# Feature-major tokens from a second layout in memory, in place of transposes, in one step of a hybrid decoder layer

**Trace summary.** The page is one execution under the profiler, slowest core; times in us unless marked ns, Lnnn a source line. Parts: engine busy times, 40 slices in busy tenths (PEclk is TensorE's granted clock), DMA queues, the critical chain, the costliest instruction groups (busy, mean ns, idle before and its releaser), DMA issues.

```text
span 356.0 us, 6728 instructions; the slowest of 8 cores (342.2 to 356.0 us)
## 1 busy us (share of the span) xinstructions
PE 329.4 (93%) x2681; PEld 284.8 (80%) x2681; DVE 183.9 (52%) x386; ACT 152.7 (43%) x335; POOL 105.1 (30%) x88
## 2 busy tenths in 40 slices
PE   0779998899999999998969999999999999999996
PEld 0759877786679988987759987978877788899996
DVE  1734788972443877654514664125354544453364
ACT  3546865543444566553323422222453244264430
POOL 0072144443054776454630045266300000000000
PEclk9988999999998999999989999699999999999999
DMA  7871122400156799978992026065600000622101
GB/s 176 265 244 66 60 62 85 147 14 0 61 156 197 211 279 299 321 160 230 205 329 113 0 93 180 25 186 173 253 1 6 0 2 0 208 72 107 63 0 63
DMA packets 17526, 45.48 MB, mean 128 GB/s; under 512 B 3663, under 2 KB 7056, under 8 KB 17496
## 3 DMA queue, kind: packets, MB, share of 16 engines
q1 hardware_dynamic: 12376, 28.27, 27.0%
q0 software_dynamic: 5120, 16.78, 15.2%
HBM read 43.63 MB, written 2.20 MB: 129 GB/s over the span
## 4 chain that ended last, share of the span: by engine, by line
PE 72%; DVE 9%; DMA 6%; ACT 5%; issue 4%; SPq 4%; POOL 1%; DVEq 0%
PE bank L697 10%; PE bank L699 10%; PE bank L698 9%; PE bank L703 8%; PE bank L704 7%; DMA page<-kpool,idx 3%; PE bank L1112 3%; DMA ssmp<-state 2%; PE bank L887 2%; PE bank L1072 2%; PE bank L721 2%; PE bank L1013 2%; ACT e L1392 2%; PE bank L758 2%; PE bank L724 1%
## 5 line engine op out<-in xcount | busy, mean ns | idle before, releaser
L697 PE MATMUL bank<-wh,xt_s 128*128 128x256 f32 (+1 forms) x288 | 86.1, 299 | 0.0
L699 PE MATMUL bank<-wl,xt_s 128*128 128x256 f32 (+1 forms) x288 | 82.6, 287 | 0.0
L698 PE MATMUL bank<-wh,xt_s 128*128 128x256 f32 (+1 forms) x288 | 82.4, 286 | 0.0
L697 PEld LDWEIGHTS bank<-wh,xt_s 128*128 128x128 f32 (+1 forms) x288 | 53.2, 185 | 5.3 <-issue 4.3
L698 PEld LDWEIGHTS bank<-wh,xt_s 128*128 128x128 f32 (+1 forms) x288 | 53.3, 185 | 0.5
L699 PEld LDWEIGHTS bank<-wl,xt_s 128*128 128x128 f32 (+1 forms) x288 | 53.1, 184 | 0.5
L649 POOL DMA_INDIRECT page<-vpool,idx x32 | 32.1, 1004 | 49.2 <-PE bank L1013 38.8
L649 POOL DMA_INDIRECT page<-kpool,idx x32 | 35.7, 1115 | 35.7 <-PE bank L699 15.2
L1468 DVE TENSOR_TENSOR wl<-raw,wh 128x1024 fp32r<-128x1024 f32 (+1 forms) x27 | 33.0, 1225 | 12.2 <-ACT wh L1186 8.4
L703 PE MATMUL bank<-xt_s,wh 128*128 128x264 f32 x144 | 38.9, 304 | 0.0
L704 PE MATMUL bank<-xt_s,wl 128*128 128x264 f32 x144 | 37.2, 292 | 0.0
(11 more groups left out here) (299 smaller groups left out, 660.2 us busy)
## 6 DMA issues: line engine op xcount, KB each, us to landing
raw<-w SPq DMA_DIRECT2D x34, 512.0 KB
xraw<-x SPq DMA_DIRECT2D x8, 512.0 KB, 5.7
raw<-w SPq DMA_DIRECT2D x2, 544.0 KB
skew_d<-band_d SPq DMA_DIRECT2D x4, 192.0 KB
xres<-xt SPq DMA_DIRECT2D x1, 528.0 KB, 3.6
yt<-ys SPq DMA_DIRECT2D x4, 132.0 KB
nwb<-norm_w SPq DMA_DIRECT2D x1, 512.0 KB, 7.4
page<-kpool,idx POOLq DMA_INDIRECT x32
```

The lines of the kernel that those rows point to most:

```text
L697: pe.matmul(out, ah, bh, start=start, stop=False)
L698: pe.matmul(out, al, bh, start=False, stop=False)
L699: return pe.matmul(out, ah, bl, start=False, stop=stop)
```

**Old kernel.**

| what | value |
|---|---|
| median of 3 runs (lowest to highest) | 356.54 us (355.55 to 360.0) |
| the profiled execution: its time, its span on the slowest core | 358.02 us, 356.0 us |
| spans of the eight cores | 342.2 to 356.0 us |
| busy share of the span: TensorE, VectorE, ScalarE, GpSimd | 93%, 52%, 43%, 30% |
| mean DMA rate over the span | 128 GB/s |
| first stage: the `suffix` matmuls (L758), one pair per tile, start at | 29.3, 35.1, 40.7, 49.5, 59.2, 69.3, 77.8, 86.1 us |
| the first own projection starts, the last `add_u` ends | 94.5, 99.6 us |
| 10 to 20 us, 20 to 30 us: TensorE busy | 9.1, 7.9 us |
| 20 to 30 us: granted TensorE clock | 0.67 |
| 30 to 70 us: TensorE busy, VectorE busy, GpSimd busy | 37.4, 32.9, 14.6 us |
| wait of TensorE for its first input | 10.1 us |
| all transposes of tokens (L691, x72): TensorE busy | 10.8 us |

**Task.**

```python
def rms_norm(x, w):
    xf = x.astype(jnp.float32)
    y = xf * lax.rsqrt(jnp.mean(xf * xf, axis=-1, keepdims=True) + RMS_EPS)
    return y * w.astype(jnp.float32)
...
    hn = rms_norm(h, norm_w).astype(h.dtype)
    z = hn @ w_in
    idx = np.cumsum(SPLITS)[:-1].tolist()
    dq, dk, dv, dg, gq, gk, gv, gg, ga = jnp.split(z, idx, axis=-1)
    dk = rms_norm(dk.reshape(B, T, DIFF_HEADS, 2, DIFF_DK), k_norm_w).astype(h.dtype)
    lg = jax.nn.log_sigmoid((ga @ gla_wa2 + gla_ba).astype(jnp.float32)) / GLA_GATE_NORM
...
    # gla_chunk: the new state
    b_last = b[:, -1]
    S_new = jnp.exp(b_last)[..., None] * S + jnp.einsum('bshd,bshe->bhde', k * jnp.exp(b_last[:, None] - b), v)
```

**Modification.** The host passes the tokens a second time, feature-major (`xf`, 512 KB for a tile of 128). A tile's `xt_s` parts are now made from it: DMA, VectorE multiplies by norm_w (`weigh`), ScalarE writes the high part, VectorE the low part, with no transpose. 1/rms is no longer in the tokens; it is applied behind the products: to the GLA keys and gates as the scale of `zs_copy`, in `masked_rstd` to the decayed keys, for k in the exponent of their own norm, for v as the scale of the copy, and norm_w enters the GLA state where its transpose is copied (`uth`, `utl`). The own tokens and the small tile are multiplied by 1/rms once more in place (`xo`), through a spread by a matmul with a diagonal (`spread_rstd`). GpSimd still splits the rows, now the raw ones, as soon as they have landed. The order of tiles now begins with the small one (`FLOW`), with its rows loaded again at the end for `add_u`. The row buffers are two deep instead of three. The relative-bias tables (`near_biases`) go from the own projections to the start of the program, and their trip through memory into the middle of the loads; the gate weights are loaded earlier and waited for separately.

```diff
 NU = NT - 1
...
+        return (j + 1) % NT
...
+        return NT if j == NT - 1 else place(j)
...
     def _(sp):
-        def load_x(j):
-            if j >= 3:
-                sp.wait_ge(xt_done, 2 * (j - 2))
-                if j >= 4:
-                    sp.wait_ge(xn_done, j - 3)
-            sp.dma_start(xraw[0:rows(j), j % 3, :], x_d[cols(j), :]).then_inc(x_in[j % 3], 16)
+        def load_x(v):
+            j = FLOW[v % NT]
+            if v >= 2:
+                sp.wait_ge(rstd_done, v - 1)
+            if v >= 4:
+                sp.wait_ge(xn_done, v - 3)
+            sp.dma_start(xraw[0:rows(j), v % 2, :], x_d[cols(j), :]).then_inc(x_in[v % 2], 16)
+        def load_xf(g):
+            i = ORDER[FLOW[g]]
+            if g >= 2:
+                sp.wait_ge(xlo_done, g - 1)
+            sp.dma_start(xf[:, g % 2, 0:KT * ROWS[i]], xf_d[:, KT * COL[i]:KT * (COL[i] + ROWS[i])])\
+              .then_inc(xf_in[g % 2], 16)
...
+        sp.dma_start(wa2b[0:16, :], wa2_d).then_inc(gate_in, 16)
+        sp.dma_start(wa2b[16:17, :], ba_d).then_inc(gate_in, 16)
+        sp.dma_start(cx[:], cx_d).then_inc(gate_in, 16)
+        load_xf(2)
         sp.dma_start(cc[:, CC["ident"].stop:], cc_d[:, CC["ident"].stop:]).then_inc(const_in, 16)
         load_x(2)
-        sp.wait_ge(ready, 1)
-        sp.dma_start(wa2b[0:16, :], wa2_d).then_inc(small_in, 16)
-        sp.dma_start(wa2b[16:17, :], ba_d).then_inc(small_in, 16)
-        sp.dma_start(cx[:], cx_d).then_inc(small_in, 16)
+        load_xf(3)
+        load_x(3)
         sp.dma_start(pages[:], pages_d.to_broadcast([P, NPAGES])).then_inc(pages_in, 16)
-        for to, of in ((c32[:], c32_d), (c4, c4_d), (relb[:], relb_d),
-                       (kwb[:], kw_d.to_broadcast([P, P])), (lamv[:, 0, :], lq_d.to_broadcast([P, P])),
+        for to, of in ((kwb[:], kw_d.to_broadcast([P, P])), (lamv[:, 0, :], lq_d.to_broadcast([P, P])),
                        (lamv[:, 1, :], lk_d.to_broadcast([P, P])), (qw[:], qw_d.rearrange("a d -> d a")),
                        (kw[:], kw_d.rearrange("a d -> d a")), (dw[:], dw_d.rearrange("a d -> d a")),
                        (gw[:], gw_d.rearrange("a d -> d a")),
                        (ssmp[:], state_d.rearrange("(m r) d e -> (r d) m e", m=2))):
             sp.dma_start(to, of).then_inc(small_in, 16)
         load_w(1)
-        for j in range(3, NT):
-            load_x(j)
-        for w in range(2, 6):
-            load_w(w)
-        for w in range(6, FIRST["v"]):
-            load_w(w)
         sp.wait_ge(near_out, 1)
         sp.dma_start(band_d, band).then_inc(band_out, 16)
+        load_xf(4)
+        load_x(4)
         sp.wait_ge(band_out, 16)
         for h in range(H):
             sp.dma_start(skew_d[h:h + 1].rearrange("o (q x) -> o q x", q=P),
                          band_d[h:h + 1, :].unsqueeze(1).to_broadcast([1, P, 384])).then_inc(skew_out, 16)
+        load_xf(5)
+        load_x(5)
         sp.wait_ge(skew_out, 16 * H)
         for h in range(H):
             rel = skew_d[h, P - 1:P - 1 + P * 383].rearrange("(q x) -> q x", x=383)
             sp.dma_start(bias[:, h, 0:P], rel[:, P:2 * P]).then_inc(bias_in, 16)
             sp.dma_start(bias[:, h, P + TS:P + EXT], rel[:, P - NMETA:P]).then_inc(bias_in, 16)
             sp.dma_start(bias[:, h, P + EXT:NEAR], rel[:, 0:P]).then_inc(bias_in, 16)
-        sp.dma_start(far_mask[:], mrow_d[:, NEAR:TOK].to_broadcast([P, FAR])).then_inc(mask_in, 16)
+        load_xf(6)
+        load_x(6)
+        sp.dma_start(far_mask[:], mrow_d[:, NEAR:TOK].to_broadcast([P, FAR])).then_inc(bias_in, 16)
+        load_xf(7)
+        load_x(7)
+        load_xf(8)
+        load_x(8)
+        load_w(2)
+        load_x(9)
+        for w in range(3, FIRST["v"]):
+            load_w(w)
         load_w(FIRST["v"])
         store_k(0)
         store_k(1)
...
+            pool.wait_ge(x_in[visit(j) % 2], 16 * (visit(j) // 2 + 1))
             if n >= 3:
                 pool.wait_ge(u_done, n - 2)
             r = rows(j)
-            pool.tensor_copy(xnh[0:r, n % 3, :], xraw[0:r, j % 3, :]).then_inc(xn_hi, 1)
+            pool.tensor_copy(xnh[0:r, n % 3, :], xraw[0:r, visit(j) % 2, :]).then_inc(xn_hi, 1)
             pool.wait_ge(xn_hi, n + 1)
-            pool.tensor_tensor(xnl[0:r, n % 3, :], xraw[0:r, j % 3, :], xnh[0:r, n % 3, :].bitcast(F32),
+            pool.tensor_tensor(xnl[0:r, n % 3, :], xraw[0:r, visit(j) % 2, :], xnh[0:r, n % 3, :].bitcast(F32),
                                ALU.subtract).then_inc(xn_done, 1)
...
-        def turn_x(j):
-            r = rows(j)
-            if j == 0:
-                pe.wait_ge(ident_in, 16)
-            for x in range(2):
-                if j == 0 and x == 0:
-                    pe.wait_ge(hn_half, 1)
-                else:
-                    pe.wait_ge(hn_done, j + 1)
-                if j >= 1:
-                    pe.wait_ge(xlo_done, 2 * (j - 1) + x + 1)
-                for k in range(HK):
-                    kk = HK * x + k
-                    ins = pe.transpose(bank[:, 4 + x, k * P:k * P + r], xraw[0:r, j % 3, kk * P:(kk + 1) * P],
-                                       ident[0:r, 0:r])
-                ins.then_inc(xt_done, 1)
...
-        def keys_gates(j):
+        def keys_gates(g):
+            j = FLOW[g]
             r = rows(j)
-            if j >= 1:
-                pe.wait_ge(zs_done, j)
-                if j - 1 not in LOGITS_LATE:
-                    pe.wait_ge(ga_out, j)
-            out, last = bank[0:r, 6, 0:W0N], KT - 1
+            if g >= 2:
+                pe.wait_ge(zs_done, g - 1)
+            out, last = bank[0:r, 4 + g % 2, 0:W0N], KT - 1
+            pe.wait_ge(xhi_done, g + 1)
             for x in range(2):
                 half_k = range(x * HK, (x + 1) * HK)
-                pe.wait_ge(xhi_done, 2 * j + x + 1)
-                if j == 0:
+                if g == 0:
                     pe.wait_ge(whi_done, x + 1)
                 for k in half_k:
                     pe.matmul(out, xth[:, k, cols(j)], weights(0, 0)[:, k, :], start=(k == 0), stop=False)
-                pe.wait_ge(xlo_done, 2 * j + x + 1)
+                pe.wait_ge(xlo_done, g + 1)
                 for k in half_k:
                     pe.matmul(out, xtl[:, k, cols(j)], weights(0, 0)[:, k, :], start=False, stop=False)
-                if j == 0:
+                if g == 0:
                     wait_lo(pe, x)
                 for k in half_k:
                     ins = pe.matmul(out, xth[:, k, cols(j)], weights(1, 0)[:, k, :], start=False, stop=(k == last))
-                if x == 0 and j - 1 in LOGITS_LATE:
-                    logits(j - 1)
+                if x == 0 and g - 1 in LOGITS_LATE:
+                    logits(g - 1, g - 2)
             ins.then_inc(zg_done, 1)
...
+        def spread_rstd():
+            pe.wait_ge(diag_r, 1)
+            pe.wait_ge(ga_out, RB_IN)
+            pe.matmul(bank[:, 6, 0:P], ones[:], xo_flat[:, 0:P], start=True, stop=True)
+            pe.matmul(bank[:, 6, P:OWNC], ones[0:EXT, :], xo_flat[0:EXT, P:OWNC], start=True, stop=True)\
+              .then_inc(rb_done, 1)
...
                                 xnl[0:r, n % 3, d], n == 0, n == NU - 1)
             ins.then_inc(u_done, 1)
-        turn_x(0)
-        for j in range(NT):
-            keys_gates(j)
-            if j + 1 < NT:
-                turn_x(j + 1)
-            turn_ga(j)
-            if j >= 1:
-                suffix(j - 1)
-            if j - 2 >= 1:
-                add_u(j - 2)
-            if j not in LOGITS_LATE:
-                logits(j)
-        add_u(NT - 2)
-        suffix(NT - 1)
+        def near_biases():
+            pe.wait_ge(table_in, 16 * 2)
+            pe.matmul(bank[0:H, 2, 0:384], relb[:], c32[:, C32["oh"]], start=True, stop=True)
+            for q in range(TS):
+                pe.matmul(bank[:, 3, q * H:(q + 1) * H],
+                          c32[:, C32["hotp"].start + q * PAGE:C32["hotp"].start + (q + 1) * PAGE], relb[:],
+                          start=True, stop=True)
+            for q in range(TS):
+                ins = pe.matmul(bank[0:TS, 3, 32 + q * H:32 + (q + 1) * H],
+                                c32[:, C32["hotn"].start + q * TS:C32["hotn"].start + (q + 1) * TS], relb[:],
+                                start=True, stop=True)
+            ins.then_inc(near_done, 1)
+        near_biases()
+        for g in range(NT):
+            keys_gates(g)
+            if g == RB_IN:
+                spread_rstd()
...
+                suffix(g - 2)
+            turn_ga(g)
+            if g - 3 >= 1:
+                add_u(g - 3)
+            if g not in LOGITS_LATE:
+                logits(g, g - 1)
+        add_u(NT - 3)
+        suffix(NT - 2)
...
-        def token_norm(j):
+        def token_norm(g):
+            j = FLOW[g]
             r = rows(j)
-            act.wait_ge(x_in[j % 3], 16 * (j // 3 + 1))
```

(258 more changed lines are left out.)

124 lines of the change are left out of this document (54 added, 70 removed).

**Estimate beforehand.** TensorE was taken to set the span: 12 us off its path (transposes 7.8, bias tables 2, first logits 2), less 5 us for VectorE, leaves 7, so 356.5 becomes 349.5 us, range 342 to 357 us.

**Outcome.** The edit cost 3.6% of the run time.

The changed kernel took 372.9 us (median of 5 runs, 367.4 to 375.2), against 356.5 us before (5 runs, 355.6 to 360.8). The ratio, which leaves disturbed runs out (some of them stand in these medians), is 1.036, with a 95% interval of 1.029 to 1.043: some 13 us slower. In the profiles the slowest core has a span of 366.9 us, after 356.0 us.

What follows compares the result with a forecast made beforehand.

Steps and rivals of the forecast that it cites:

- the tiles would come near 8 us apart: First stage: with VectorE and GpSimd sharing the port, tiles come near 8 us apart instead of 8.5 to 9.
- the transposes' 7.8 us would be gained on the path in full: First stage, TensorE: removing the transposes, 0.87 us a tile, saves some 7.8 us for nine tiles, all on the path.
- VectorE's new work between SBUF tiles meets GpSimd's port and takes back about 5 us: First stage: VectorE's work between SBUF tiles, about 3.8 us a tile, waits whenever GpSimd has the port; 5 us taken off.
- the second scaling of the own tokens: Own tokens: scaling them a second time adds some 4 us of VectorE's time.
- The strongest rival: Tiles 1 to 5 starved by loads, the others over 10 us by the port: about 365 us; slower by over 2%: 0.12.
- the bias tables left the path: Program start: bias tables move to a time in which TensorE waits for its first input, saving 2 us.
- the first logits no longer waited for a small load: First logits: gate weights loaded early and waited for alone, an estimated 2 us back.

**Why the prediction was wrong.**

The forecast was 349.5 us, a gain of 7; the kernel came out about 13 us slower.

**The main cause of the slower time** is a ring of dependences over three engines, which the change closed, with more work of VectorE in it. TensorE transposes the gates of a tile only behind the suffix sum, which needs the log decay that ends VectorE's round; VectorE's next round begins with the copy of these gates; and in the round it waits for an exponential on ScalarE that stands behind the high part of a later tile. With two orders changed (the gates' transpose ahead of the suffix sum on TensorE, as before, and the exponential ahead of the high part on ScalarE) the ratio to the kernel before fell from 1.036 to 1.016, 7 of the 13 us, with nothing left out. With the weighing and the high and low part at the end of each round instead it was 1.059. In the changed kernel's profile TensorE waits 18.6 us for the log decay and the decay's exponential. One round shows most of it: from the sixth to the seventh gates' transpose every core takes 15.0 us, where it took 9.7 us before, and 10.4 to 11.3 us with the two orders changed. The rest of the loss lies mostly ahead of the fourth tile and is open (below).

**That the tiles would come near 8 us apart: this step failed.** From the fourth to the ninth gates' transpose a tile took 10.4 us, where it took 9.1 us before. The forecast added up the work of the engines, 7.5 us of VectorE and GpSimd against 7.2 us of TensorE, as if they ran side by side. But a round is the chain around the ring and not the larger of the sums: in nearly every round of the changed kernel VectorE idles 0.9 to 3.2 us ahead of the gates' copy, and in five of the seven that have decayed keys 1.4 us ahead of them.

**That the transposes' 7.8 us would be gained on the path in full: this step failed too.** Their time was read as cost because TensorE was busy. But they stood between a tile's product and the transpose of its gates, and covered ScalarE's copy in between. In the kernel with the two orders changed, GpSimd's work and the second scaling cut and six loads left out, the step from the last four matmuls of a product to the gates' transpose is 1.24 us in the last four tiles, where it was 1.38 us with the transposes: 0.14 us a tile instead of 0.87. A whole round there is 8.40 us, and 8.46 us in the kernel before with the same cut of GpSimd's work and with all transposes: of 0.87 us next to nothing was gained. The sign stood in the profile of before: the small tile, the last, has no transposes behind its product, and there TensorE waited 0.5 us for the copy. The changed kernel had filled that gap with the suffix sum, and that tied TensorE to the end of VectorE's round.

**That VectorE's new work between SBUF tiles meets GpSimd's port and takes back about 5 us: the stall was right, its share is smaller and not settled.** The low part, which read PSUM before and never took over 0.69 us a half, took up to 3.43 us in the changed kernel, and the second scaling's sum 3.47 us beside a subtraction of GpSimd of 2.39 us. The Trainium skill ("SBUF — State Buffer", section "Who interferes with whom") says that an operation of VectorE with two SBUF inputs contends with one of GpSimd that reads SBUF, and that one with at most one SBUF input, outside the modes that use both ports, does not; the traces agree, with these numbers. But the kernel before paid as well: with GpSimd's work on the rows cut, it became 1.4% faster (ratio 0.986, 0.977 to 0.995), and the changed kernel 1.9% (1.036 to 1.017). What the change added by the port is the difference of these two, half a per cent, and the intervals allow anything from nothing to over 1%. In the profiles the cut took 6.8 us off the fourth to the ninth tile of the changed kernel and 3.7 us off the same stretch of the old one, so about 3 us of it came with the change. Without the cut in the old kernel the whole 7 us would have been booked as a cause.

**That the second scaling of the own tokens (one more product with 1/rms) costs 4 us of VectorE's time: about the right size, and on the path.** With it cut from 132 to 2 columns the kernel came to 1.020, 5 to 6 us back. It stands in the ring, in the round of 15.0 us, which fell to 12.9 us.

**The strongest rival, loads that starve the first tiles while the port stretches the others to over 10 us, was not the cause either.** With six of the feature-major loads left out the kernel took 370.6 us, and with the bias table's trip through memory moved behind the loads the ratio was 1.037 (1.033 to 1.042). Only with the two orders changed, GpSimd's work cut and the second scaling out did leaving out the loads count (361.3 to 355.5 us). Rounds of over 10 us did come, but with the stalls still there the two orders alone took the longest from 15.0 to 10.8 us.

**What the clock took was not in the sum.** Between its first matmul and the sums of the decays TensorE had 24.9 us without work, and 5.8 us in the kernel before (medians of the eight cores), and it ran at half speed for longer. On the slowest core the rate fell behind holes of 5.0, 2.0 and 6.1 us, and stayed behind one of 2.7 us. After, that core: four matmuls took 0.50 us from start to start, then came a hole of 5 us, and then 0.91 to 1.07 us for four:

```profile
34.89 0.66 PE L749 MATMUL bank<-wh,xt_s 128*128 128x272 f32 x4
35.39 0.66 PE L753 MATMUL bank<-wl,xt_s 128*128 128x272 f32 x4
41.02 1.19 PE L780 MATMUL bank<-wa2b,ga_t 17*128 17x256 f32 x2 [4.97 <-ACT edec L1275]
42.14 1.27 PE L746 MATMUL bank<-wh,xt_s 128*128 128x272 f32 x4
43.21 1.11 PE L749 MATMUL bank<-wh,xt_s 128*128 128x272 f32 x4
44.12 1.11 PE L753 MATMUL bank<-wl,xt_s 128*128 128x272 f32 x4
```

The granted clock from 40 to 50 us is 0.67: a mixture of the level of 2.4 GHz and that of 1.2 GHz. Counting each such group of four matmuls of the key product as 0.4 us too long, and the matmuls of the GLA state by their step over 0.23 us, the first stage lost some 8 us at the lower level, and 4 to 5 us before (medians of the eight cores): an estimate of 3 to 4 us of the loss. The Trainium skill ("TensorE: Matmul & The Clock Gate", section "What's actually happening") says that the array's clock is halved by default and that activity releases it; the rows agree, with 0.91 us for four matmuls at the start of the program and 0.50 us later.

**What the forecast had right:** the bias tables left the path (they start at 3.2 us of the span, and the stretch from the decays' sums to the query norms fell from 10.7 to 7.2 us in the medians), and the first logits no longer waited for a small load.

**Open:** of the loss, 6.6 us lie ahead of the fourth tile. There TensorE waits 4.6 us for the first weights' low part, which VectorE takes behind the weighing of a tile still on its way, and runs at the lower clock until about 29 us (slowest core). With the two orders changed 5.8 us of the 6.6 were still there, and no kernel gave back more than 1.5 us of them; that was the one with six loads left out, as VectorE waits for one of them between the third and the fourth tile (3.5 us on the slowest core). With the low part ahead of the weighing the first gates' transpose came 1.8 us earlier, in a kernel that lost more later. How the rest divides between the new order of tiles, the late inputs and the clock was not isolated.

**What to carry to other kernels.**

Before work is taken off the busiest engine, look at what that engine would wait for in its place: work that covers another engine's copy costs less than its time, and here 0.87 us of transposes a tile were worth 0.14 us. Follow one round of a pipelined loop through all the in-order programs until it comes back to its start; if it closes, the round takes the length of that chain, whatever the busy shares say, and all that is added to it shows; two changes of order were worth 7 us here, most of them in the one round to which work had been added. An experiment that takes a suspect out of the new kernel says what it costs there; only the same cut in the old kernel says how much of it the change brought.

**What the runs showed of the hardware that was not expected.**

The granted clock of the page and the matmuls' own rate do not always agree. On the changed kernel's slowest core the clock column reads 1.00 from 10 to 30 us, and yet four matmuls of 272 columns took 0.9 us from start to start up to about 29 us, as in the stretch in which the column reads 0.67, and 0.50 us later. The step between matmuls was the surer sign here.
